# First pair of a seven-product block as eight products; token sums on VectorE; down result scaled per token

### What does this kernel compute?

```python
rms_norm(x, g)  = x * rsqrt(mean(x*x) + eps) * g
swiglu(h, up, down): g, u = split(h @ up);  return (silu(g) * u) @ down      # up 1024 x 5632, down 2816 x 1024
for l in range(2):                                  # 512 prompt tokens and 8 x 8 sample tokens, all float32
    if l == 1: k_new, v_new = shared_kv(x, ...)
    x = x + 0.5 * swiglu(rms_norm(x, g_ffn1[l]), w_ffn1_up[l], w_ffn1_down[l])
    x = x + mix(rms_norm(x, g_mix[l])) @ w_out[l]   # layer 0: mLSTM, layer 1: stick-breaking; both with memory attention
    x = x + 0.5 * swiglu(rms_norm(x, g_ffn2[l]), w_ffn2_up[l], w_ffn2_down[l])   # the two blocks that change
```

### What does the change do?

In both blocks the first pair is computed as a whole product: two column chunks times two feature halves give four "whole" units, each of 48 matmuls on half of the features and all tokens, eight products of 24 matmuls in all (192) in place of seven (168). It reads `act_hi` and `act_lo` for all eight chunks, which are now made straight from `x_t` with the gain, chunk by chunk. No weight sums are made for this pair. The token sums t1 to t4 are subtracted by VectorE instead of GpSimd, t1 and t2 in the first pair, t3 and t4 in the second, and t1 gets a place of its own in `bx_hi` and `bx_lo`. `rinv` now multiplies the gate half alone (576 elements instead of 1152, twice per pair); the up half stays unscaled, and the down result of each tile is multiplied by `rinv` (and 0.5) in two operations into `tmp`, which a third adds to `x_t`. `tmp` is also where two products of a pair are kept, so ScalarE's copies there wait for the last down tile of the part before. `halves(a)` views 576 columns as two times 288.

```diff
         for part, chunks in enumerate(SEVEN_PARTS):
-            if part:
+            if part > 1:
                 slot = (slot + 1) % 4
             self.first.append(first)
             self.pairs_of.append(range(len(self.pair_at), len(self.pair_at) + chunks // 2))
             for p in range(chunks // 2):
                 self.pair_at.append(len(self.units))
+                if len(self.pair_at) == 1:
+                    for i in range(4):
+                        unit(("whole", 0, i))
+                    continue
 ...
-        bx_hi = sb("bx_hi", [P, 3, QD, HALF], F32R, scope=seven)
-        bx_lo = sb("bx_lo", [P, 3, QD, HALF], F32R, scope=seven)
+        bx_hi = sb("bx_hi", [P, 4, QD, HALF], F32R, scope=seven)
+        bx_lo = sb("bx_lo", [P, 4, QD, HALF], F32R, scope=seven)
 ...
+        def factor_sum(dve, W, name):
+            n = int(name[1])
+            dve.wait_ge(S.xg_ready, W.xg(QD if n == 1 else KD))
+            if n == 2:
+                dve.wait_ge(S.b_lo, W.factor("t1"))
+            if n > 2:
+                dve.wait_ge(S.t_ready, W.t(2))
+            a, b = (("t1", "b11"), ("b22", "t1"), ("t2", "b11"), ("b21", "t2"))[n - 1]
+            dve.tensor_tensor(factors_raw[name], factors_raw[a], factors_raw[b], ALU.subtract).then_inc(S.t_ready, 1)
 ...
+            def chunk_hi(k):
+                act.activation(act_hi[:, k, :], x_t[:, k, :], ACT.Copy, scale=gains[:, k:k + 1]).then_inc(S.b_hi, 1)
 ...
                     act.wait_ge(S.tile_done, n + 1)
-                    for k in range(QD):
-                        act.activation(act_hi[:, k, first_half], xg0[:, k, first_half], ACT.Copy).then_inc(S.b_hi, 1)
-                    act.wait_ge(S.t_ready, W.t(1))
-                    factor_hi(act, W, "t1")
+                    chunk_hi(0)
+                    chunk_hi(1)
                 act.wait_ge(region_free[j], n // 2 + 1)
                 for m in range(2):
-                    x_gained(2 * t + m)
-                if t == 3:
-                    unit_hi(act, W, 2, base)
-                for m in range(2):
                     square(act, m, 2 * t + m, g, 2 * t + m)
-
-        def out_dve(dve, base, g, W):
-            def first_lo(k):
-                dve.wait_ge(S.b_hi, W.factor("b11") - QD + k + 1)
-                dve.tensor_tensor(act_lo[:, k, first_half], xg0[:, k, first_half], act_hi[:, k, first_half].bitcast(F32),
-                                  ALU.subtract).then_inc(S.b_lo, 1)
+                    if t == 3:
+                        chunk_hi(2 + m)
+                    else:
+                        x_gained(2 * t + m)
+            for k in range(4, KD):
+                chunk_hi(k)
+            unit_hi(act, W, 2, base)
+            for k in (6, 7):
+                x_gained(k)
 ...
+            def chunk_lo(k):
+                dve.wait_ge(S.b_hi, W.factor("t1") - KD + k)
+                dve.scalar_tensor_tensor(act_lo[:, k, :], x_t[:, k, :], gains[:, k:k + 1], act_hi[:, k, :].bitcast(F32),
+                                         ALU.mult, ALU.subtract).then_inc(S.b_lo, 1)
 ...
+                    if t == 3:
+                        chunk_lo(m)
                     x = halves(x_t[:, 2 * t + m, :])
                     ins = dve.scalar_tensor_tensor(x, region(j)[:, 2 * m:2 * m + 2, 0:HALF], 1.0, x, ALU.mult, ALU.add)
                 ins.then_inc(region_free[j], 1)
                 for m in range(2):
                     sum_square(dve, m, g, 2 * t + m)
+                    if t == 3:
+                        chunk_lo(2 + m)
+            for k in range(4, KD):
+                chunk_lo(k)
 ...
+                    for quarter in range(4) if pair < 2 else (0, 2, 1, 3):
                         if pair == 0:
                             sp.wait_ge(S.lo_ready, base + 3 + quarter // 2)
+                        elif pair == 1:
+                            sp.wait_ge(S.part_lo, W.lo(quarter + 1))
 ...
-        def seven_pool(pool, W):
-            def factor(out, a, b):
-                pool.tensor_tensor(out, a, b, ALU.subtract).then_inc(S.t_ready, 1)
-
 ...
+            def whole_unit(v):
+                m, kq = divmod(v, 2)
+                pe.wait_ge(S.part_lo, W.lo(v + 1))
+                order = [(s, k) for k in range(QD) for s in range(2)] if m == 0 else [(s, k) for s in range(2) for k in range(QD)]
+                for s, kk in order:
+                    k = QD * kq + kk
+                    if m == 0 and s == 0:
+                        pe.wait_ge(S.b_lo, W.factor("t1") - KD + k)
+                    if v == 2 and s == 1 and kk == 0:
+                        pe.wait_ge(S.rinv_kept, norm + 1)
+                    for step, (w, a) in enumerate(((hi, act_hi), (hi, act_lo), (lo, act_hi))):
+                        for h in range(2):
+                            last = pe.matmul(psum[:, 4 * m + 2 * s + h, 0:HALF], w[:, kk, s, :], a[:, k, h * HALF:(h + 1) * HALF],
+                                             start=(k == 0 and step == 0), stop=(k == KD - 1 and step == 2))
+                last.then_inc(S.part_done, 1)
+
 
+            whole_unit(0)
+            norm_sums_pe(pe, norm)
+            whole_unit(1)
+            norm_spread_pe(pe, norm)
+            whole_unit(2)
+            whole_unit(3)
             for part, chunks in enumerate(SEVEN_PARTS):
                 half = chunks // 2
                 for p, pair in enumerate(W.pairs_of[part]):
-                    v, new = W.pair_at[pair], pair == 0
-                    if p == 0 and part:
+                    if pair == 0:
+                        continue
+                    v, new = W.pair_at[pair], pair == 1
+                    if new:
+                        pe.wait_ge(S.h_mixed, q * sum(FF_PARTS) + 1)
+                    elif p == 0:
                         pe.wait_ge(S.down_done, W.down(4 * part - 1))
-                    elif pair == 1:
-                        pe.wait_ge(S.rinv_kept, norm + 1)
-                    elif p:
+                    else:
                         pe.wait_ge(S.c_step, W.c(pair - 1, 2))
-                    up_unit(v + W.A11, "by chunk" if new else None)
-                    if p:
+                    up_unit(v + W.A11)
+                    if not new and p:
                         pe.wait_ge(S.c_step, W.c(pair - 1, 3))
                     up_unit(v + W.S1, new)
-                    if p:
+                    if new:
+                        pe.wait_ge(S.h_mixed, q * sum(FF_PARTS) + 2)
+                    elif p == 0:
+                        pe.wait_ge(S.down_done, W.down(4 * part))
+                    else:
                         pe.wait_ge(S.c_step, W.c(pair - 1, 6))
-                    elif part:
-                        pe.wait_ge(S.down_done, W.down(4 * part))
                     up_unit(v + W.S2, new)
-                    if new:
-                        norm_sums_pe(pe, norm)
-                        pe.wait_ge(S.p_copied, W.copied(pair, 1))
-                    elif p:
+                    if not new and p:
                         pe.wait_ge(S.c_step, W.c(pair - 1, 7))
-                    up_unit(v + W.A12, new)
-                    if new:
-                        norm_spread_pe(pe, norm)
-                    pe.wait_ge(S.p_copied, W.copied(pair, 2 if new else 1))
+                    up_unit(v + W.A12)
+                    pe.wait_ge(S.p_copied, W.copied(pair, 1))
                     up_unit(v + W.S3, new)
-                    if new:
-                        pe.wait_ge(S.c_step, W.c(pair, 1))
-                    else:
-                        pe.wait_ge(S.p_copied, W.copied(pair, 2))
-                    up_unit(v + W.S4, new)
-                    pe.wait_ge(S.c_step, W.c(pair, 2 if new else 1))
+                    pe.wait_ge(S.p_copied, W.copied(pair, 2))
+                    up_unit(v + W.S4)
+                    pe.wait_ge(S.c_step, W.c(pair, 1))
                     up_unit(v + W.A22, new)
 ...
-                if pair:
+                if pair > 1:
                     act.wait_ge(S.c_step, W.c(pair - 1, 5))
+                    act.wait_ge(S.down_done, W.down(4 * next(x for x, pairs in enumerate(W.pairs_of) if pair in pairs)))
                 act.activation(p_kept[which], both(up_bank(W, pair, i)), ACT.Copy).then_inc(S.p_copied, 1)
 ...
+                        ahead(0)
+                        factor_hi(act, W, "t1")
+                        norm_act(act, norm)
+                        ahead(1)
                         factor_hi(act, W, "t2")
-                        factor_hi(act, W, "b21")
-                        ahead(v)
-                        ahead(v + 1)
-                        keep(v + W.S1, 1)
-                        factor_hi(act, W, "b22")
-                        norm_act(act, norm)
-                        act.wait_ge(S.t_ready, W.t(3))
+                        silu(ups, 0)
+                        ahead(2)
+                        h_high(ups, 0, 0)
+                        ahead(3)
+                        silu(ups, 1)
```

(152 more changed lines are left out.)

85 lines of the change are left out of this document (20 added, 65 removed).

### What did one profiled run look like?

The page is one execution under the profiler, slowest core; times in us unless marked ns, Lnnn a source line. Parts: engine busy times, 40 slices in busy tenths (PEclk is TensorE's granted clock), DMA queues, the critical chain, the costliest instruction groups (busy, mean ns, idle before and its releaser), DMA issues.

```text
span 2687.7 us, 43233 instructions
## 1 busy us (share of the span) xinstructions
PE 2526.1 (94%) x18467; PEld 2392.3 (89%) x18467; DVE 1476.9 (55%) x1799; ACT 913.0 (34%) x1225; POOL 125.2 (5%) x213
## 2 busy tenths in 40 slices
PE   6999999999988798999999999999998978999998
PEld 6999999999755597999999999999995558999998
DVE  7333345573354348686785344334543836966866
ACT  5222223443122324343344322222324734433332
POOL 1000000000111101000000100000011021000000
PEclk8999999999889789999999999999997989999999
DMA  5222322222222212232322322332232051223231
GB/s 179 82 83 73 92 75 81 62 68 79 56 62 69 68 48 63 79 102 72 110 63 94 117 79 70 86 94 66 90 126 75 2 170 48 89 70 109 64 110 67
DMA packets 313443, 221.33 MB, mean 82 GB/s; under 512 B 13257, under 2 KB 305377, under 8 KB 313300
## 3 DMA queue, kind: packets, MB, share of 16 engines
q1 hardware_dynamic: 304148, 185.84, 23.5%
q0 software_dynamic: 9152, 33.43, 3.9%
HBM read 206.78 MB, written 12.45 MB: 82 GB/s over the span
## 4 chain that ended last, share of the span: by engine, by line
PE 76%; DVE 16%; DMA 3%; issue 2%; ACT 2%; SPq 0%; DVEq 0%; ACTq 0%
PE psum L631 41%; PE psum L1422 10%; PE psum L657 6%; PE psum L1364 5%; DVE wlo L1212 3%; DMA raw<-in_w_ffn_up 2%; PE psum L2709 1%; PE psum L1993 1%; PE psum L2052 1%; PE psum L2044 1%; PE psum L2307 1%; DVE raw L1229 1%; DVE mixed L1553 1%; DVE mixed L1526 1%; DVE mixed L1513 1%
## 5 line engine op out<-in xcount | busy, mean ns | idle before, releaser
L631 PE MATMUL psum<-act_hi,whi 128*128 128x288 f32 (+1 forms) x2096 | 452.4, 298 | 6.6 <-DVE act_lo L3023 2.3
L631 PE MATMUL psum<-act_lo,whi 128*128 128x288 f32 (+1 forms) x2096 | 451.2, 297 | 0.0
L631 PE MATMUL psum<-act_hi,wlo 128*128 128x288 f32 (+1 forms) x2096 | 451.0, 297 | 0.0
L610 DVE TENSOR_TENSOR wlo<-raw,whi 128x2048 fp32r<-128x2048 f32 x114 | 261.1, 2291 | 167.2 <-ACT whi L603 167.1
L631 PEld LDWEIGHTS psum<-act_hi,whi 128*128 128x128 f32 (+1 forms) x2096 | 335.4, 186 | 9.2 <-DVE act_lo L3023 2.7
L1207 ACT ACTIVATE whi<-raw 128x1024 fp32r<-128x1024 f32 (+2 forms) x218 | 210.5, 975 | 382.0 <-PE psum L1422 171.1
L631 PEld LDWEIGHTS psum<-act_hi,wlo 128*128 128x128 f32 (+1 forms) x2096 | 335.8, 186 | 0.3
L631 PEld LDWEIGHTS psum<-act_lo,whi 128*128 128x128 f32 (+1 forms) x2096 | 335.4, 186 | 0.3
L1212 DVE TENSOR_TENSOR wlo<-raw,whi 128x1024 fp32r<-128x1024 f32 (+2 forms) x218 | 248.8, 1142 | 104.2 <-ACT whi L1207 104.2
L603 ACT ACTIVATE whi<-raw 128x2048 fp32r<-128x2048 f32 x114 | 217.1, 1904 | 121.3 <-PE psum L631 118.3
L1364 PE MATMUL psum<-act_hi,whi 128*128 128x288 f32 x704 | 209.4, 297 | 15.2 <-DVE wlo L1212 12.5
(11 more groups left out here) (458 smaller groups left out, 4825.3 us busy)
## 6 DMA issues: line engine op xcount, KB each, us to landing
raw<-in_w_ffn_up SPq DMA_DIRECT2D x88, 512.0 KB, 5.0
raw<-in_w_ffn_up SPq DMA_DIRECT2D x176, 256.0 KB, 3.8
raw<-in_w_ffn_down SPq DMA_DIRECT2D x80, 384.0 KB, 3.7
raw<-in_w_ffn_down SPq DMA_DIRECT2D x32, 320.0 KB, 3.6
raw<-in_w_out SPq DMA_DIRECT2D x16, 512.0 KB, 4.4
raw<-in_w_in_a SPq DMA_DIRECT2D x14, 512.0 KB, 4.5
raw<-in_w_in_a SPq DMA_DIRECT2D x16, 384.0 KB, 3.9
raw<-in_w_kv SPq DMA_DIRECT2D x12, 512.0 KB, 4.1
```

Of the source, the lines that this page charges most:

```text
L610: dve.tensor_tensor(wlo[j][:, :], raw[j][:, :], whi[j][:, :].bitcast(F32), ALU.subtract) \
L631: last = pe.matmul(psum[0:width, 4 * j + 2 * m + h, 0:HALF], w[:, k, cols], a[:, k, h * HALF:(h + 1) * HALF], start=(k == 0 and step == 0) ...
```

### How long did it take before?

| what | before |
|---|---|
| time, median of 3 runs (lowest to highest) | 2689.8 us (2683.68 to 2694.65) |
| the profiled execution: own time, span | 2689.32 us, 2687.7 us |
| mean granted TensorE clock | 0.961 |
| TensorE matmul busy | 2526.1 us, 94% of the span |
| VectorE / ScalarE / GpSimd busy | 1476.9 (55%) / 913.0 (34%) / 125.2 us (5%) |
| the first block, 1008 to 1436 us: TensorE / VectorE busy | 401.89 / 331.32 us of 428 |
| the second block, 2258 to 2687 us: TensorE / VectorE busy | 401.07 / 318.37 us of 429 |

### What was expected?

The prediction took TensorE fed by VectorE as the bound. Per block 9.2 + 2.3 + 5.0 - 3.35 - 1.5 - 1.5 = 10.15 us, 20.3 us for two, took 2689.8 to 2669.5 us, range 2652 to 2686.

### What happened to the run time?

Change in run time: -1.1%.

| what | before | after |
|---|---|---|
| time, median (lowest to highest), 6 runs each | 2692.23 us (2683.68 to 2700.88) | 2663.2 us (2656.25 to 2669.92) |
| ratio to before, with its 95% interval | | 0.9893 (0.9865 to 0.9922) |
| the profiled execution: own time, span | 2689.32 us, 2687.7 us | 2666.12 us, 2664.5 us |
| TensorE matmul / VectorE / GpSimd busy | 2526.1 / 1476.9 / 125.2 us | 2530.1 / 1465.9 / 100.4 us |

The account below looks back on a forecast made before the run.

Parts of the forecast that it names:

- Factor waits of 9.2 us removed: First pair of each block: TensorE no longer waits for split token factors, all 9.2 us a block gained.
- 2.3 us back from the slow unit behind the wait: Unit right behind the longest factor wait took 5.61 us instead of 3.35; without the pause, 2.3 us less a block.
- One product more, 3.35 us: First pair of each block: one added product of 24 matmuls costs 3.35 us.
- Shorter scalings, 5.0 us net of the down tiles at the start of each later part: Halved rinv scalings cut 10.9 us of low-weight-half waits; 5.0 us a block taken, as dearer down tiles delay later parts.
- 1.5 us of stalls from t3 and t4 on VectorE: Second pair of each block: VectorE sums t3 and t4, 2 x 1.36 us, of which 1.5 us counted as stalls.
- The way to the slower side (VectorE full all through): Sums, splits and down scalings overfill VectorE, waits return in second and third pair; about 2705 us; chance of slower 0.08.
- The last down tile 1.5 us later: End of each block: the last down tile, now two products and a sum, ends the block 1.5 us later.

### Why was the prediction right, and which terms were off?

The main cause of the 29 us is that three of the four token sums no longer stand between the output projection and the first pair's products. Before, TensorE stood still for 6.8 and 2.3 us in each block for the factors of the seven-product scheme, and after the longer wait its granted clock was 0.5 for more than 4 us. With the first pair done in eight products, and everything else as before (old scaling), the first part of each block fell from 89.2 to 79.6 and 79.9 us and the kernel from 2689.96 to 2668.2 us. With seven products kept and those three sums and their splits simply left out, the first part fell just as far, to 79.1 and 78.8 us. With seven products kept and the sums only moved from GpSimd to VectorE it fell to 85.1 and 85.0 us (2684.26 us in all), so less than half of the gain lies in which engine makes them. The other half of the change, the scaling, gave 2686.28 us alone against 2689.96.

Point by point, per block. The predicted time was 2669.5 us in a range of 2652 to 2686, the measured one 2663.2. The "first part" of a block is its first three pairs, up to the first down product.

- **Factor waits of 9.2 us removed: right.** After the change there is none.
- **2.3 us back from the slow unit behind the wait: in part.** Before, in the first block, the granted clock was 0.50 from 1023 to 1027.6 us, right after the long wait: 4.6 us of matmuls at half speed, 2.3 us lost. After the change TensorE waits 1.9 us for the first split chunk (1.1 us before), and a half-clock stretch of 3.4 us follows, some 1.7 us lost, so 0.6 us came back. In the second block there were two such stretches before, behind both factor waits, some 3.9 us lost, and one of 3.4 us after the change, so about 2.2 us came back.
- **One product more, 3.35 us: right in size.** 72 matmuls of seven-product units took 9.80 us, 0.136 us each, so 24 of them take 3.3 us.
- **Shorter scalings, 5.0 us net of the down tiles at the start of each later part: right in size.** With the scaling alone, the stretches up to the last part's first down product became 5.0 us shorter in the first block and 5.2 in the second.
- **What the sum had no term for: the weight waits that the whole pair takes away.** The prediction let only the shorter scalings eat into the waits for low weight halves. They fell by 7.0 us in the first block (10.9 to 3.9) and by 6.8 in the second (9.1 to 2.3). With the whole pair alone they fell in the first parts from 4.8 to 0.9 and from 3.6 to 1.2 us, as a pair without weight sums gives VectorE less to do.
- **1.5 us of stalls from t3 and t4 on VectorE: none.** In the changed kernel's first part TensorE waits 2.4 us in all, 1.9 of them at its start; with the sums back on GpSimd the first part is 76.8 us, the same. The sum charged 1.5 us for them that didn't come.
- **The way to the slower side (VectorE full all through): didn't come.** VectorE's busy time fell, 1476.9 to 1465.9 us. What it lost: two scalings of 0.6 us in ten pairs of each block, the weight sums and combining steps of the first pair, and the stretching of three operations in each block's first part from 1.2 to about 3.6 us. That pays for the four sums and the dearer down tiles.
- **The last down tile 1.5 us later: the mis-sized term in the first block.** TensorE's wait ahead of the key/value product grew from 3.2 to 8.0 us, 4.8 us; the stretch from the last part's first down matmul to that product grew by 3.8 us. In the second block the end grew by 1.3 us, as predicted. The step that failed was to count the last tile alone. In the first block VectorE also makes the next stage's splits and sums of squares behind each tile, and the last part's tiles are short. One of them is 4 chunks x 2 x 3 x 2 = 48 matmuls, 48 x 0.133 = 6.4 us. Before, VectorE's operations on the last part's tiles started 6.40 us apart, at TensorE's pace, but for the last, which has a long split in front of it:

```profile
1407.31 1.36 DVE L1618 SCALAR_TENSOR_TENSOR x_t<-psum,x_t 128x1152 f32<-128x1152 f32 x1 [1.35 <-PE psum L1422]
1413.71 1.36 DVE L1618 SCALAR_TENSOR_TENSOR x_t<-psum,x_t 128x1152 f32<-128x1152 f32 x1
...
1420.11 1.36 DVE L1618 SCALAR_TENSOR_TENSOR x_t<-psum,x_t 128x1152 f32<-128x1152 f32 x1 [0.71 <-PE psum L1422]
...
1428.26 1.36 DVE L1618 SCALAR_TENSOR_TENSOR x_t<-psum,x_t 128x1152 f32<-128x1152 f32 x1
```

After the change the groups of two products and one sum follow one another 7.05 us apart or more, with the work for the next stage in between (from the chain that ended last):

```profile
1387.17 1.43 DVE work L1654 x2
...
1388.63 1.37 DVE x_t L1658
...
1390.02 0.79 ACT act_hi L900
...
1394.92 1.34 DVE work L1654 x2
...
1401.97 1.34 DVE work L1654 x2
...
1411.48 1.43 DVE work L1654 x2
1412.94 1.37 DVE x_t L1658
```

So VectorE is now the slower of the two and its lateness adds up over the tiles: the last group starts 24.3 us behind the first, against 20.95 us before. These 3.4 us, and the 1.45 us by which the last group itself is longer (the predicted term), make the 4.8 us. In the second block no next stage's splits and sums of squares are made behind the tiles, the groups start 6.40 us apart before and after, and only the last tile's cost shows. With the scaling alone the wait was 8.0 us, with the whole pair alone 3.2 us, so this cost belongs to the scaling.

The predicted sum was 10.15 us a block; the profiled blocks gave 10.6 and 14.4 us, 25.0 together. That the first block came out so close is luck. All terms but the last tile's came to 11.65 us, and the stretches up to the last part gave 15.7 us in the first block and 16.1 in the second; the last part and the end then took back 5.1 and 1.7 us, where the sum had 1.5. (1.3 of the 5.1 us lie in the last part; it is as long with the whole pair alone, 84.1 us, and why is not traced.) In the first block the two misses cancel. The mechanism, the factor waits, was the predicted one.

The medians differ by 29 us (interval 21 to 36). What lies between 25 and 29 is not traced to the change: the stretch ahead of the first block differed by up to 10 us between profiled executions of kernels with the same code there.

### What carries over to other kernels?

- A scheme that saves products by sums of its inputs (seven for eight) costs its sums at the moment the inputs appear. Where the previous stage has just ended and nothing else can fill TensorE, do the first piece plainly, and make the sums while it runs: here, with the whole pair alone, 3.3 us of extra matmuls came with about 9 us less waiting in each block's first part, and that part became 9.6 and 9.3 us shorter. In the first block 2.3 us of half clock went too, and about 1 us is not traced.
- Work taken off a tight loop and put "once per tile" elsewhere must be counted in the shortest tile's period, with all else that engine does per tile. The token scale moved to the down result gained 5.0 us in the pairs of the first block (with the scaling alone) and lost 3.9 us of it again at its end, where four short tiles, each with other VectorE work behind it, are followed at once by a product that needs them. In the second block, without that other work, it lost 1.7 us.

### What did the runs show of the hardware?

A GpSimd subtraction of 128x1152 float32 took 2.67 us where it started first, and 3.49 and 3.56 us where it started while a VectorE operation with two SBUF inputs ran; VectorE takes 1.36 us for the same. It holds up such VectorE operations: 128x1024 took 3.45, 3.64 and 3.67 us beside it and 1.22 us without it. The Trainium skill, "SBUF — State Buffer", section "Who interferes with whom", says that a VectorE instruction with two SBUF inputs contends with a GpSimd instruction that reads SBUF, and that the port pair they share is an exclusive lock. The traces agree, and they show the two engines taking turns: each of the three stretched VectorE operations ended 1.1 us after the GpSimd operation that it met, and the two longer GpSimd operations ended 2.5 us after the VectorE operation that ran when they started. So both lose by the overlap.

The same short idle stretch did not always have the same effect on TensorE's granted clock. In the changed kernel, in the whole pair alone, and with the sums back on GpSimd, TensorE waits 1.89 us at the start of each block. In five of these six places a granted clock of 0.5 follows; in the first block of the whole pair alone it stays at 1.00. The kernel before shows the same of its second factor wait, 2.3 us in either block: a half-clock stretch follows in the second block (0.54 from 2287 to 2290 us), none in the first (1.00 from 1036 to 1041 us). So about 1.7 us a block came or stayed away without a change of the kernel. The kernel before, behind its long wait:

```profile
1023.00:1027.60 4.60, 4.60 (x20) 4.60 (x21) 4.60 (x3) 1.07 (x2) 3.56 (x1) 0.50 0.00 0
```

The changed kernel, around the wait of 1.89 us:

```profile
1003.00:1005.00 2.00, 0.15 (x1) 0.18 (x2) 1.11 (x2) 1.44 (x2) 0.00 (x0) 1.00 0.00 0
1005.00:1008.00 3.00, 3.00 (x14) 3.00 (x15) 2.25 (x4) 1.21 (x2) 0.00 (x0) 0.53 0.02 5
```

The whole pair alone, around the same wait:

```profile
1000.00:1002.00 2.00, 0.44 (x4) 0.21 (x2) 0.63 (x1) 1.44 (x2) 0.00 (x0) 1.00 0.00 0
1002.00:1009.00 7.00, 5.88 (x42) 5.67 (x43) 6.25 (x10) 4.72 (x8) 0.00 (x0) 1.00 0.02 4
```

The columns of these windows are the stretch and its length, busy us and count of TensorE matmul, weight load, VectorE, ScalarE and GpSimd, then the granted clock, DMA share and GB/s.
